# Output-norm inverse root by way of DRAM instead of the tensor engine, in a hybrid RWKV-7 and window-attention block

## The chip, the cores and the metric

One Trainium2 chip, one core. The metric is the time of one execution on the device in microseconds (us), as a median of runs. The profile is one execution with the hardware profiler on. The engines are named as the profile names them: PE is the tensor engine (PEld its weight loads), DVE the vector engine, ACT the scalar engine, POOL the gpsimd engine, SP the engine that issues most weight loads.

## What is computed

One transformer block on 512 tokens and 1024 channels: an RWKV-7 time mix (16 heads of 64 channels), window attention, two projections mixed by gates, and a convolutional feed-forward part. The change is inside the normalisation of the time mix's output:

```python
y = tm(y)                                   # (tokens, heads, 64)
mean = jnp.mean(y, axis=-1, keepdims=True)
var = jnp.mean(jnp.square(y - mean), axis=-1, keepdims=True)
y = (y - mean) * lax.rsqrt(var + GN_EPS)    # one inverse root per token and head
y = y.reshape(B, T, RWKV_DIM) * lnx_w + lnx_b
bonus = jnp.sum(rh * kh * r_k, axis=-1, keepdims=True) * vh   # one sum per token and head
y = (y + bonus.reshape(B, T, RWKV_DIM)) * g
```

Both `rsqrt(var + eps)` and the bonus sum are one number per token and head, and both must be multiplied into tiles whose partitions are channels. So each has to be spread over the 64 partitions of its head.

## The kernel before

Channels lie on the partitions and the 512 tokens in the free dimension, so that a pair of heads is one tile of 128x512. The eight pairs are worked on in a software pipeline: in round n (1 to 7) all engines run `scan` of pair n-1 (the recurrence over four chunks of 128 tokens), `scores` of pair n, and `invert` of pair n (a triangular inverse in seven levels, `lv` 0 to 6). The output of pair d = n-1 is finished inside round n. Each engine has its own program, written out in order, and semaphores join them; nothing is reordered at run time. Into the places at which PE would wait, the kernel puts pieces of independent matmuls, `fill(place)`: one piece is the three matmuls of L2026 to L2028. The table `FILL` says how many pieces each place gets; the place "scores" and the place "centred" get one each.

The steps of round n that the change touches, in the order of each engine:

- PE: the score products (L2242), `norm_var` (L2177: mean squares of the output by row, and the bonus sums beside them), one piece of filling, `turned_var` (L2228: one transpose of the deviations), transposes of v (`z`) and `bp`, `deviations` (four transposes of `ysq` into bank 6, by the helper at L2183), one piece, then the transposes of `kp`, which wait for all eight masked scores (`g_ready` n*8+8), and then `invert`.
- ACT: `norm_square`, then `deviation`: `brow` (bonus sums) copied out of PSUM at L1026 and `yrow` (the square root) at L1027, with `std_ready`.
- DVE: the masked copies `masked(n, f)` for f = 0 to 5 (L1513), `deviations` (L1501: the reciprocal of 8 columns by token; L1488: its spread over 512 columns into `ysq`), `masked` for f = 6 and 7, the value tokens (L1478, L1480), and in `invert` L1563 and L1574. At level 3 comes `scaled_output` (L1526: output times bank 6 of PSUM), at level 4 `with_bonus` (L1530), at level 5 `gated` (L1536).
- POOL: `bonus_product` (L736), a gate store (L725), `remainder` (L729), then `bonus_back`: store `brow` to DRAM (L797), wait, and two loads (L800) that read it back with each row repeated over its 64 partitions. Then the norms of the next pair's keys are loaded in the same way into `kqn` (L791), after `rstd_ps`, since `kqn` lies in the same memory as `ysq`; then the bonus product with v (L831). DVE uses `kqn` first in the next round's `scan` (L1436).

Of the kernel before, what the change touches and what calls it, by code (L numbers as in the profile page):

```python
# [28 lines left out]
F32 = mybir.dt.float32  # L29
# [3 lines left out]
ALU = mybir.AluOpType  # L33
ACT = mybir.ActivationFunctionType
AX = mybir.AxisListType.X

P = 128
# [3 lines left out]
NT = T // P  # L41
C = 128
HD = 64
PAIRS = 8
# [78 lines left out]
def build(nc, x, norm1_g, w_in, rwkv_mu, w0, w2, a0, a2, g2, k_k, k_a, r_k, lnx_w, lnx_b,  # L123
          b_qkv, attn_sink, gate_b, w_proj_a, w_proj_b, w_out, norm2_g, w_up, conv_w,
          conv_b, w_down, normf_g, out):
    with ExitStack() as ctx:
# [3 lines left out]
        def sem(name):  # L130
            return ctx.enter_context(nc.semaphore(name))


        ident = sb("ident", [P, P])
# [19 lines left out]
        eps_col = sb("eps_col", [P, 2])  # L154
# [62 lines left out]
        z = at(ZR, "z", [P, 24, T])  # L217
# [9 lines left out]
        take = taker(WR, arena_bytes)  # L227
# [14 lines left out]
        take = taker(PREP, arena_bytes)  # L242
# [9 lines left out]
        take = taker(shared, arena_bytes)  # L252
# [4 lines left out]
        take = taker(shared, shared + 10 * K)  # L257
        ysq = take("ysq", [P, T])
# [7 lines left out]
        up = take("up", [P, 2, P])  # L266
        zp = take("zp", [P, P])

        yrow = take("yrow", [P, P])
        stm = take("stm", [P, 2, P])  # L270
        rkones = take("rkones", [P, P])
        brow = take("brow", [P, P])
        lih = take("lih", [P, T], F32R)
        take = taker(KVR, PREP)
        gb = take("gb", [P, NT, 2, 2 * C])
# [46 lines left out]
        gates = nc.dram_tensor("gates_scratch", (16, P, T), F32, kind="Internal").ap()  # L322
        attn = nc.dram_tensor("attn_scratch", (P, KT, T), F32, kind="Internal").ap()
        key_rows = nc.dram_tensor("key_scratch", (P, P), F32, kind="Internal").ap()
        bonus_rows = nc.dram_tensor("bonus_scratch", (P, P), F32, kind="Internal").ap()
        wsum = nc.dram_tensor("weight_scratch", (FH, P, 4, T), F32, kind="Internal").ap()
        ps = [ctx.enter_context(nc.psum_tensor(f"ps{b}", [P, T], F32)) for b in range(8)]

# [56 lines left out]
        krow_ready = sem("krow_ready")  # L385
        krow_stored = sem("krow_stored")
        kqn_in = sem("kqn_in")
        brow_stored = sem("brow_stored")
        bonus_in = sem("bonus_in")
        product_ready = sem("product_ready")  # L390
        tanh_ready = sem("tanh_ready")
# [238 lines left out]
        def _(pool):  # L630
# [92 lines left out]
            def gate_out(t):  # L723
                pool.wait_ge(ps_free, N_GATE + t + 1)
                pool.dma_start(gates[t], gst[:, t % 2, :]).then_inc(gate_stored[t % 2], 16)  # L725

            def remainder(n):
                pool.wait_ge(n1_ready, n + 1)
                pool.tensor_tensor(n2[:, :, :, :], gb[:, :, :, 0:C], n1[:, :, :, :], ALU.subtract)\  # L729
                    .then_inc(n2_ready, 1)  # L730
# [54 lines left out]
            def by_head(rows, c):  # L785

                return rows.rearrange("(j c) t -> c j t", j=NT)[c:c + 1].to_broadcast([HD, NT, P])

            def key_norms_in(n):
                for h in range(2):  # L790
                    pool.dma_start(kqn[h * HD:(h + 1) * HD, :].rearrange("p (j t) -> p j t", j=NT),  # L791
                                   by_head(key_rows, 2 * n + h)).then_inc(kqn_in, 16)

            def bonus_back(d):

                pool.wait_ge(std_ready, d + 1)
                pool.dma_start(bonus_rows, brow[:, :]).then_inc(brow_stored, 16)  # L797
                pool.wait_ge(brow_stored, 16 * (d + 1))
                for h in range(2):
                    pool.dma_start(z[h * HD:(h + 1) * HD, d + 8, :]  # L800
                                   .rearrange("p (j t) -> p j t", j=NT),
                                   by_head(bonus_rows, h)).then_inc(bonus_in, 16)

            pool.wait_ge(krow_ready, 1)
            pool.dma_start(key_rows, krow[:, :]).then_inc(krow_stored, 16)
# [12 lines left out]
            for n in range(1, PAIRS):  # L818
                if n == PAIRS - 1:
                    for i in range(3):  # L820
                        attention_back(i)
                bonus_product(n)
                if 3 * n - 1 >= FILL_V:
                    gate_out(3 * n - 1 - FILL_V)
                remainder(n)
                bonus_back(n - 1)
                if n < PAIRS - 1:
                    pool.wait_ge(rstd_ps, n)
                    key_norms_in(n + 1)
                pool.wait_ge(bonus_in, 32 * n)  # L830
                pool.tensor_tensor(z[:, n + 7, :], z[:, n + 15, :], z[:, n + 7, :], ALU.mult)\  # L831
                    .then_inc(product_ready, 1)
                for t in (3 * n, 3 * n + 1):
                    if t >= FILL_V:
                        gate_out(t - FILL_V)
# [30 lines left out]
        def _(act):  # L866
# [156 lines left out]
            def deviation(d, bank=6):  # L1023
                act.wait_ge(var_ps, d + 1)
                if d < PAIRS - 1:
                    act.activation(brow[:, :], ps[6][:, P:2 * P], ACT.Copy)  # L1026
                act.activation(yrow[:, :], ps[bank][:, 0:P], ACT.Sqrt, bias=eps_col[:, 1:2])\  # L1027
                    .then_inc(std_ready, 1)

            og = PARAMS["bg"][0]  # L1030
# [303 lines left out]
        def _(dve):  # L1334
# [161 lines left out]
                chain(dve.tensor_scalar(krow[:, :], krow[:, :], 1e-12, None, ALU.max))  # L1496
                dve.reciprocal(krow[:, :], krow[:, :]).then_inc(krow_ready, 1)

            def deviations(d):
                dve.wait_ge(std_ps, d + 1)  # L1500
                chain(dve.reciprocal(by_token(ystd[:, :]), by_token(ps[6][:, P:2 * P])))  # L1501
                spread(ysq, ystd).then_inc(vex_ready, 1)

# [17 lines left out]

            def scaled_output(d):

                dve.wait_ge(rstd_ps, d + 1)
                dve.wait_ge(y_scaled, d + 1)
                chain(dve.tensor_tensor(ysb[:, :], ysb[:, :], ps[6][:, :], ALU.mult))  # L1526

            def with_bonus(d):
                dve.wait_ge(product_ready, d + 1)
# [156 lines left out]
            n = N_RKV + t  # L1686
# [14 lines left out]
            for n in range(1, PAIRS):  # L1701
                key, rates, factor, modified, removed, a_tilde, r_tilde, b_hat, k_hat = prepare(n)
                scan(n - 1, {("first",): [key], (0, "u"): [rates], (0, "s"): [factor],
                             (1, "u"): [modified], (1, "s"): [removed], (2, "u"): [a_tilde],
                             (2, "s"): [r_tilde], (3, "z"): [b_hat], (3, "u"): [k_hat]})
                weights(N_FILL + 3 * n)
                fill_low(3 * n - 1)
                for f in range(6):
                    masked(n, f)
                deviations(n - 1)  # L1710
                for f in range(6, 8):
                    masked(n, f)
                value_tokens(n)
                invert(n, n - 1, n < PAIRS - 1)
# [6 lines left out]
            def last_output(d):  # L1721
                dve.wait_ge(y_scaled, d + 1)
                chain(dve.tensor_tensor(ysb[:, :], ysb[:, :], ps[3][:, :], ALU.mult))
                dve.wait_ge(rstd_ps, d + 1)
                chain(dve.tensor_tensor(ysb[:, :], ysb[:, :], ps[6][:, :], ALU.mult))
                dve.tensor_tensor(tile(d), ysb[:, :], bp[:, :], ALU.add).then_inc(pair_done, 1)

# [14 lines left out]
            y_lo(1, 0, 0)  # L1742
            y_lo(1, 1, 1)
            y_lo(1, 2, 2)
            deviations(PAIRS - 1)
            last_output(PAIRS - 1)
            weights(N_PROJ + 2)
            y_lo_of(yal[:, 7, :], z[:, 7, :], yah[:, 7, :], 8)
# [258 lines left out]
        def _(pe):  # L2007
# [188 lines left out]
                                        stop=n == PAIRS - 1)  # L2196
                ins.then_inc(ss_ps, 1)

            def deviations(d):
                pe.wait_ge(vex_ready, d + 1)  # L2200
                turned(6, ysq).then_inc(rstd_ps, 1)

            def bonus(d, bank=5):
# [21 lines left out]

            def turned_var(d):
                pe.wait_ge(std_ready, d + 1)
                pe.transpose(ps[6][:, P:2 * P], yrow[:, :], ident[:, :]).then_inc(std_ps, 1)  # L2228

            def scores(n, d, fill):  # L2230

                pe.wait_ge(ops_ready, n + 1)
                if n == 0:
                    pe.wait_ge(ps_free, N_FILL - 1)
                for f in range(0, 8, 2):
                    src, j0 = (bp, kp)[f // 4], f % 4
                    if f == 6:
                        pe.wait_ge(g_ready, n * 8 + 2)
                    for j in range(j0, j0 + 2):
                        for h in range(2):  # L2240
                            hs = slice(h * HD, (h + 1) * HD)
                            ins = pe.matmul(ps[SCORE_BANK[f + h]][:, (j - j0) * 2 * C:  # L2242
                                                                  (j - j0 + 1) * 2 * C],
                                            src[hs, j * C:(j + 1) * C], ar[hs, 1 - n % 2, j, :],
                                            start=True, stop=True)
                            if j > j0:
                                ins.then_inc(g_ps, 1)
                if d is not None:
                    norm_var(d)
                fill("scores")  # L2250
                if d is not None:
                    turned_var(d)
                pe.wait_ge(g_ready, n * 8 + 3)
                turned(2, z[:, n + 16, :]).then_inc(tok_ps, 1)
                pe.wait_ge(g_ready, n * 8 + 4)
                turned(3, bp).then_inc(tok_ps, 1)
                if d is not None:
                    deviations(d)
                fill("centred")
                pe.wait_ge(g_ready, n * 8 + 8)  # L2260
                turned(1, kp).then_inc(tok_ps, 1)
# [249 lines left out]
            pe.wait_ge(yl_ready, 6)  # L2511
            for k in range(2):
                tb.low(k)
            deviations(PAIRS - 1)
            pe.wait_ge(yl_ready, 7)
            for k in range(2, 4):
                tb.low(k)
# [173 lines left out]
```

## Time and profile before

| | us |
|---|---|
| median of 3 runs | 1037.6 (1037.37 to 1037.64) |
| span of the profiled execution, first to last instruction | 1035.3 |
| PE busy | 1023.1 (99%) |
| DVE busy | 743.2 (72%) |
| ACT busy | 518.1 (50%) |
| POOL busy | 218.8 (21%) |
| one round of the pair pipeline (rounds 1 to 7 lie at about 256 to 557 us) | 42.3 |

The runs take 2.3 us more than the span, for what lies ahead of the first and behind the last instruction. A matmul's duration in the profile overlaps the next one's: what a matmul costs PE is the distance from its start to the next start (0.23 us for 128x512, against 0.39 us shown). The same is true, less strongly, on DVE and ACT.

### The profile page before, as it was taken

To read this page: it belongs to the slowest core of one execution; us is meant where nothing else is said; L and a number is where in the kernel's file an instruction comes from. 1 tells how busy PE (TensorE), PEld (TensorE's weight loads), DVE (VectorE), ACT (ScalarE), POOL (GpSimd) and SP (SyncE) were. 2 spreads that over 40 slices of the span, in tenths; PEclk is the share of its full clock that TensorE was granted. 3 is DMA by queue.
4 is the path that set the end of the run, shared out by engine and by line. 5 is a ranking of instruction groups with operands and counts; after the bars stand their busy time and mean duration, and the time that the engine had idled before them with its cause. 6 is when DMAs were issued, how large, how long until landed. Compare 5 with 4: busy or idle time off the path is not lost.

```text
span 1035.3 us, 17866 instructions
## 1 busy us (share of the span) xinstructions
PE 1023.1 (99%) x6666; PEld 825.4 (80%) x6666; DVE 743.2 (72%) x1233; ACT 518.1 (50%) x869; POOL 218.8 (21%) x290
## 2 busy tenths in 40 slices
PE   8999999999999999999999999999999999999997
PEld 6888888778777777777877888888888888888886
DVE  5334667788988878788777466357777777789786
ACT  6435766844535445344544332365445544457744
POOL 8542346220221312303220444200000000000000
PEclk9999999999999999999999999999999999999999
DMA  7874465430303313123335876713323333336663
GB/s 204 234 219 143 132 223 179 101 82 25 82 25 72 85 62 86 44 73 90 117 97 161 252 235 219 248 40 103 101 87 96 101 101 87 95 117 215 205 190 117
DMA packets 161287, 133.20 MB, mean 129 GB/s; under 512 B 32729, under 2 KB 137735, under 8 KB 161223
## 3 DMA queue, kind: packets, MB, share of 16 engines
q1 hardware_dynamic: 147552, 88.37, 29.3%
q0 software_dynamic: 13520, 43.90, 13.8%
q8 instruction: 44, 0.72, 0.3%
q14 instruction: 20, 0.16, 0.1%
q10 hardware_dynamic: 151, 0.04, 0.0%
HBM read 111.83 MB, written 20.45 MB: 128 GB/s over the span
## 4 chain that ended last, share of the span: by engine, by line
PE 95%; DVE 1%; ACT 1%; issue 1%; DMA 1%; POOL 0%; ACTq 0%; DVEq 0%; POOLq 0%
PE ps L2070 14%; PE ps L2073 14%; PE ps L2072 14%; PE ps L2026 6%; PE ps L2028 5%; PE ps L2027 5%; PE ps L2611 3%; PE ps L2612 3%; PE ps L2613 3%; PE ps L2242 3%; PE ps L2372 2%; PE ps L2393 2%; PE ps L2183 2%; PE ps L2545 1%; PE ps L2546 1%; PE ps L2547 1%
## 5 line engine op out<-in xcount | busy, mean ns | idle before, releaser
L1340 DVE TENSOR_TENSOR wlo<-raw,whi 128x1024 fp32r<-128x1024 f32 x106 | 142.2, 1341 | 126.5 <-ACT whi L874 108.6
L874 ACT ACTIVATE whi<-raw 128x1024 fp32r<-128x1024 f32 x116 | 122.8, 1059 | 128.9 <-PE ps L2073 117.2
L2070 PE MATMUL ps<-xnh,whi 128*128 128x512 f32 x336 | 130.7, 389 | 0.0
L2072 PE MATMUL ps<-xnl,whi 128*128 128x512 f32 x336 | 130.7, 389 | 0.0
L2073 PE MATMUL ps<-xnh,wlo 128*128 128x512 f32 x336 | 130.7, 389 | 0.0
L2070 PE MATMUL ps<-xh,whi 128*128 128x512 f32 x232 | 91.5, 394 | 1.0 <-DVE xl L1358 1.0
L2072 PE MATMUL ps<-xl,whi 128*128 128x512 f32 x232 | 90.4, 390 | 0.0
L2073 PE MATMUL ps<-xh,wlo 128*128 128x512 f32 x232 | 90.3, 389 | 0.0
L2026 PE MATMUL ps<-xh,whi 128*128 128x512 f32 x192 | 88.6, 462 | 0.0
L2028 PE MATMUL ps<-xh,wlo 128*128 128x512 f32 x192 | 76.0, 396 | 0.0
L2027 PE MATMUL ps<-xl,whi 128*128 128x512 f32 x192 | 75.2, 392 | 0.0
L2070 PEld LDWEIGHTS ps<-xnh,whi 128*128 128x128 f32 x336 | 63.1, 188 | 13.2
L2072 PEld LDWEIGHTS ps<-xnl,whi 128*128 128x128 f32 x336 | 63.1, 188 | 13.2
L2073 PEld LDWEIGHTS ps<-xnh,wlo 128*128 128x128 f32 x336 | 63.1, 188 | 12.9
L1076 ACT ACTIVATE xx<-ps 128x256 f16<-128x256 f32 x96 | 32.2, 383 | 68.9 <-PE ps L2279 68.1
L2070 PEld LDWEIGHTS ps<-xh,whi 128*128 128x128 f32 x232 | 43.5, 188 | 11.6 <-DVE wlo L1340 1.2
L2073 PEld LDWEIGHTS ps<-xh,wlo 128*128 128x128 f32 x232 | 43.6, 188 | 9.2
L2072 PEld LDWEIGHTS ps<-xl,whi 128*128 128x128 f32 x232 | 43.6, 188 | 8.7
L1859 DVE TENSOR_TENSOR sq<-ps,rs 128x512 f32<-128x512 f32 x44 | 30.4, 691 | 23.4 <-PE ps L2073 18.4
L736 POOL TENSOR_TENSOR z<-z,kmod 128x512 f32<-128x512 f32 x8 | 15.9, 1984 | 135.9 <-DVE kp L1469 135.9
L2028 PEld LDWEIGHTS ps<-xh,wlo 128*128 128x128 f32 x192 | 36.0, 188 | 8.1
L1593 DVE TENSOR_TENSOR yy<-ps,yy 128x256 f16<-128x256 f32 x96 | 36.2, 419 | 8.6 <-PE ps L2322 8.1
(424 smaller groups left out, 2483.0 us busy)
## 6 DMA issues: line engine op xcount, KB each, us to landing
raw<-in_w_in SPq DMA_DIRECT2D x108, 256.0 KB, 3.3
raw<-in_w_up SPq DMA_DIRECT2D x88, 256.0 KB, 3.0
wrow<-in_w_down POOLq DMA_DIRECT2D x22, 512.0 KB, 4.8
raw<-weight_scratch SPq DMA_DIRECT2D x44, 256.0 KB, 3.5
raw<-in_w_down SPq DMA_DIRECT2D x32, 256.0 KB, 2.9
weight_scratch<-wrow POOLq DMA_DIRECT2D x11, 512.0 KB, 3.4
gates_scratch<-gst POOLq DMA_DIRECT2D x16, 256.0 KB, 3.2
raw<-in_w_proj_b SPq DMA_DIRECT2D x16, 256.0 KB, 4.1
```

Source lines behind the costliest of these rows:

```text
L874: act.activation(flat(whi[:, hb]), flat(raw[:, b]), ACT.Copy).then_inc(w_hi, 1)
L1076: act.activation(dst, src, ACT.Copy).then_inc(x_ready, 1)
L1340: dve.tensor_tensor(flat(lo[:, hb]), flat(raw[:, b]), flat(hi[:, hb]).bitcast(F32), ALU.subtract).then_inc(w_lo, 1)
L1593: dve.tensor_tensor(yg, low_half(ps[2 * g][:, :], lv), yg, ALU.add)\
L2026: pe.matmul(o, whi[:, hb, k, :], self.hi(k), start=k == 0, stop=False)
L2027: pe.matmul(o, whi[:, hb, k, :], self.lo(k), start=False, stop=False)
L2028: ins = pe.matmul(o, wlo[:, hb, k, :], self.hi(k), start=False, stop=k == KT - 1)
L2070: pe.matmul(ps[bank][:, :], whi[:, hb, k, :], hi(k), start=first and k == 0, stop=False)
L2072: pe.matmul(ps[bank][:, :], whi[:, hb, k, :], lo(k), start=False, stop=False)
L2073: ins = pe.matmul(ps[bank][:, :], wlo[:, hb, k, :], hi(k), start=False, stop=last and k == kn - 1)
L2242: ins = pe.matmul(ps[SCORE_BANK[f + h]][:, (j - j0) * 2 * C: (j - j0 + 1) * 2 * C], src[hs, j * C:(j + 1) * C], ar[hs, 1 - n % 2, j, :], s ...
L2611: pe.matmul(o, h_hi, hi[:, cols], start=start, stop=False)
```

## The change

The four transposes of `ysq` and the transpose of `yrow` leave PE in rounds 1 to 7 (only the last pair, d = 7, keeps them). DVE no longer takes 8 columns and spreads them: it takes the reciprocal of the whole 128x128 tile `yrow` in place. `yrow` and `brow` become the two halves of one tile `norm_row`, which POOL stores to DRAM in one transfer of 128 KB (`rows_out`, ahead of `remainder`) and reads back in four spread loads (`rows_back`, behind `remainder`): two of the bonus sums as before, and two of the inverse roots into `ysq`. `scaled_output` multiplies by `ysq` in SBUF. The loads of the next key norms move behind the bonus product on POOL and behind `scaled_output` (semaphore `y_normed`).

```diff
-            def bonus_back(d):
+            def rows_out(d):
                 pool.wait_ge(std_ready, d + 1)
-                pool.dma_start(bonus_rows, brow[:, :]).then_inc(brow_stored, 16)
-                pool.wait_ge(brow_stored, 16 * (d + 1))
-                for h in range(2):
-                    pool.dma_start(z[h * HD:(h + 1) * HD, d + 8, :]
-                                   .rearrange("p (j t) -> p j t", j=NT),
-                                   by_head(bonus_rows, h)).then_inc(bonus_in, 16)
+                pool.wait_ge(row_inverse, d + 1)
+                pool.dma_start(norm_rows, norm_row[:, :, :]).then_inc(rows_stored, 16)
+
+            def rows_back(d):
+                pool.wait_ge(rows_stored, 16 * (d + 1))
+                for part, dst, arrived in ((1, z[:, d + 8, :], bonus_in), (0, ysq, rstd_in)):
+                    for h in range(2):
+                        pool.dma_start(dst[h * HD:(h + 1) * HD, :].rearrange("p (j t) -> p j t", j=NT),
+                                       by_head(norm_rows[:, part, :], h)).then_inc(arrived, 16)
...
+                rows_out(n - 1)
                 remainder(n)
-                bonus_back(n - 1)
-                if n < PAIRS - 1:
-                    pool.wait_ge(rstd_ps, n)
-                    key_norms_in(n + 1)
+                rows_back(n - 1)
                 pool.wait_ge(bonus_in, 32 * n)
                 pool.tensor_tensor(z[:, n + 7, :], z[:, n + 15, :], z[:, n + 7, :], ALU.mult)\
                     .then_inc(product_ready, 1)
+                if n < PAIRS - 1:
+                    pool.wait_ge(y_normed, n)
+                    key_norms_in(n + 1)
...
-            def deviations(d):
-                dve.wait_ge(std_ps, d + 1)
+            def inverse_rows(d):
+                dve.wait_ge(std_ready, d + 1)
+                dve.reciprocal(yrow, yrow).then_inc(row_inverse, 1)
...
             def scaled_output(d):
-                dve.wait_ge(rstd_ps, d + 1)
+                dve.wait_ge(rstd_in, 32 * (d + 1))
                 dve.wait_ge(y_scaled, d + 1)
-                chain(dve.tensor_tensor(ysb[:, :], ysb[:, :], ps[6][:, :], ALU.mult))
+                dve.tensor_tensor(ysb[:, :], ysb[:, :], ysq[:, :], ALU.mult).then_inc(y_normed, 1)
+                dve.wait_ge(y_normed, d + 1)
...
                 for f in range(6):
                     masked(n, f)
-                deviations(n - 1)
+                inverse_rows(n - 1)
                 for f in range(6, 8):
                     masked(n, f)
...
                 fill("scores")
-                if d is not None:
-                    turned_var(d)
                 pe.wait_ge(g_ready, n * 8 + 3)
                 turned(2, z[:, n + 16, :]).then_inc(tok_ps, 1)
                 pe.wait_ge(g_ready, n * 8 + 4)
                 turned(3, bp).then_inc(tok_ps, 1)
-                if d is not None:
-                    deviations(d)
                 fill("centred")
                 pe.wait_ge(g_ready, n * 8 + 8)
                 turned(1, kp).then_inc(tok_ps, 1)
```

## Rows read from the trace of the kernel before

**Rows 1.** Page, part 1: busy time of the engines, share of the span, instructions.

```profile
PE 1023.1 (99%) x6666; PEld 825.4 (80%) x6666; DVE 743.2 (72%) x1233; ACT 518.1 (50%) x869; POOL 218.8 (21%) x290
```

**Rows 2.** Windows, round 3: length; PE, PEld, DVE, ACT, POOL busy; granted clock; DMA.

```profile
344.70:387.00 42.30, 42.30 (x426) 32.76 (x426) 34.99 (x82) 19.17 (x38) 10.22 (x11) 1.00 0.26 71
```

**Rows 3.** Timeline, PE and its weight loads, round 3: start, length, instruction [idle before].

```profile
346.06 0.27 PE L2228 MATMUL ps<-ident,yrow 128*128 128x128 f32 x1
346.17 0.60 PE L2183 MATMUL ps<-ident,z 128*128 128x128 f32 x4
346.61 0.60 PE L2183 MATMUL ps<-ident,bp 128*128 128x128 f32 x4
347.10 0.65 PE L2183 MATMUL ps<-ident,ysq 128*128 128x128 f32 x4
347.51 0.48 PE L2026 MATMUL ps<-xh,whi 128*128 128x512 f32 x1
...
348.06 0.40 PE L2028 MATMUL ps<-xh,wlo 128*128 128x512 f32 x1
...
348.43 0.42 PEld L2183 LDWEIGHTS ps<-ident,kp 128*128 128x128 f32 x4 [0.42 <-DVE gk L1513]
...
351.52 0.41 PE L2299 MATMUL ps<-yy,n 128*128 128x64 f16 x8
```

**Rows 4.** Source line L2183, all rounds: idle of PEld until DVE's copy (us, times).

```profile
  DVE gk L1513: 2.8, 7
```

**Rows 5.** Timeline of DVE, round 3.

```profile
345.34 0.76 DVE L1513 COPY_PREDICATED gk<-causal,ps 128x512 f32<-128x512 uint32 x1
...
346.37 0.21 DVE L1501 RECIPROCAL ystd<-ps 128x8 f32<-128x8 f32 x1 [0.27 <-PE ps L2228]
346.61 0.43 DVE L1488 COPY ysq<-ystd 128x512 f32<-128x512 f32 x1
346.96 0.75 DVE L1513 COPY_PREDICATED gk<-causal,ps 128x512 f32<-128x512 uint32 x1
...
347.62 0.76 DVE L1513 COPY_PREDICATED gk<-causal,ps 128x512 f32<-128x512 uint32 x1
...
350.18 1.28 DVE L1574 TENSOR_TENSOR yy<-ps,level_mask 128x512 f16<-128x512 f32 x2
...
358.13 0.68 DVE L1526 TENSOR_TENSOR ysb<-ysb,ps 128x512 f32<-128x512 f32 x1
...
370.84 0.75 DVE L1436 SCALAR_TENSOR_TENSOR kkn<-z,par,kqn 128x512 f32<-128x512 f32 x1
```

**Rows 6.** Timeline of ACT, round 3.

```profile
345.57 0.36 ACT L1027 ACTIVATE yrow<-ps,eps_col 128x128 f32<-128x128 f32 x1
```

**Rows 7.** Source line L1497, the one 128x128 reciprocal (ns min/median/max).

```profile
L1497 DVE RECIPROCAL krow<-krow x1: 954/954/954, 197.6 to 197.6; 128x128 f32<-128x128 f32 x1
```

**Rows 8.** Timeline of POOL, round 3.

```profile
346.97 2.14 POOL L729 TENSOR_TENSOR n<-gb,n 128x1024 f16<-128x1024 f32 x1 [3.69 <-ACT n L1056]
349.05 0.56 POOL L797 DMA_DIRECT2D bonus_scratch<-brow  x1
351.16 1.27 POOL L800 DMA_DIRECT2D z<-bonus_scratch  x2 [1.55 <-DMA bonus_scratch<-brow]
```

**Rows 9.** Timelines of DVE and POOL, round 0, then DVE's same line in round 3.

```profile
222.64 0.78 DVE L1563 TENSOR_TENSOR xx<-n,first_level 128x1024 f16<-128x1024 f16 x1
...
220.71 2.16 POOL L729 TENSOR_TENSOR n<-gb,n 128x1024 f16<-128x1024 f32 x1
...
349.58 0.68 DVE L1563 TENSOR_TENSOR xx<-n,first_level 128x1024 f16<-128x1024 f16 x1
```

**Rows 10.** Source lines L797 and L791, then L791 in round 1: issue to landing.

```profile
DMA to landing us min/median/max: 1.8/1.8/3.0
...
DMA to landing us min/median/max: 4.2/4.8/6.7
...
DMA to landing us min/median/max: 4.5/5.2/6.0
```

More of the change, by code:

```diff
@@ L267, in build @@
         zp = take("zp", [P, P])
-        yrow = take("yrow", [P, P])
+        norm_row = take("norm_row", [P, 2, P])
+        yrow, brow = norm_row[:, 0, :], norm_row[:, 1, :]
         stm = take("stm", [P, 2, P])
         rkones = take("rkones", [P, P])
-        brow = take("brow", [P, P])
         lih = take("lih", [P, T], F32R)
@@ L324, in build @@
         key_rows = nc.dram_tensor("key_scratch", (P, P), F32, kind="Internal").ap()
-        bonus_rows = nc.dram_tensor("bonus_scratch", (P, P), F32, kind="Internal").ap()
+        norm_rows = nc.dram_tensor("norm_scratch", (P, 2, P), F32, kind="Internal").ap()
         wsum = nc.dram_tensor("weight_scratch", (FH, P, 4, T), F32, kind="Internal").ap()
@@ L387, in build @@
         kqn_in = sem("kqn_in")
-        brow_stored = sem("brow_stored")
+        row_inverse = sem("row_inverse")
+        rows_stored = sem("rows_stored")
+        rstd_in = sem("rstd_in")
+        y_normed = sem("y_normed")
         bonus_in = sem("bonus_in")
@@ L1025, in deviation @@
                 if d < PAIRS - 1:
-                    act.activation(brow[:, :], ps[6][:, P:2 * P], ACT.Copy)
-                act.activation(yrow[:, :], ps[bank][:, 0:P], ACT.Sqrt, bias=eps_col[:, 1:2])\
+                    act.activation(brow, ps[6][:, P:2 * P], ACT.Copy)
+                act.activation(yrow, ps[bank][:, 0:P], ACT.Sqrt, bias=eps_col[:, 1:2])\
                     .then_inc(std_ready, 1)
@@ L1497, in key_factors, with last_deviations @@
                 dve.reciprocal(krow[:, :], krow[:, :]).then_inc(krow_ready, 1)
-            def deviations(d):
-                dve.wait_ge(std_ps, d + 1)
+            def inverse_rows(d):
+                dve.wait_ge(std_ready, d + 1)
+                dve.reciprocal(yrow, yrow).then_inc(row_inverse, 1)
+            def last_deviations():
+                dve.wait_ge(std_ps, 1)
                 chain(dve.reciprocal(by_token(ystd[:, :]), by_token(ps[6][:, P:2 * P])))
@@ L1723, in last_output @@
                 chain(dve.tensor_tensor(ysb[:, :], ysb[:, :], ps[3][:, :], ALU.mult))
-                dve.wait_ge(rstd_ps, d + 1)
+                dve.wait_ge(rstd_ps, 1)
                 chain(dve.tensor_tensor(ysb[:, :], ysb[:, :], ps[6][:, :], ALU.mult))
@@ L1744, in _ @@
             y_lo(1, 2, 2)
-            deviations(PAIRS - 1)
+            last_deviations()
             last_output(PAIRS - 1)
@@ L2197, in key_sums, with last_deviations @@
                 ins.then_inc(ss_ps, 1)
-            def deviations(d):
-                pe.wait_ge(vex_ready, d + 1)
+            def last_deviations():
+                pe.wait_ge(vex_ready, 1)
                 turned(6, ysq).then_inc(rstd_ps, 1)
@@ L2227, in turned_var @@
                 pe.wait_ge(std_ready, d + 1)
-                pe.transpose(ps[6][:, P:2 * P], yrow[:, :], ident[:, :]).then_inc(std_ps, 1)
+                pe.transpose(ps[6][:, P:2 * P], yrow, ident[:, :]).then_inc(std_ps, 1)
             def scores(n, d, fill):
@@ L2513, in _ @@
                 tb.low(k)
-            deviations(PAIRS - 1)
+            last_deviations()
             pe.wait_ge(yl_ready, 7)
```

## The prediction, made before the result was known

> **What bounds the kernel now.** I read the page first. Its first part says that PE is busy for 99% of the span and DVE for 72% [rows 1]; so the reader's first thought is that work taken off PE comes off the time. But a busy PE in this profile is one whose matmuls overlap, so I went on to the stretches by round: the work repeats every 42.3 us, and in such a stretch PE shows 42.3 us busy, DVE 35.0, ACT 19.2, POOL 10.2, at full clock [rows 2]. DVE has only 7 us to spare in 42, and PE and DVE hand work to each other dozens of times in a round. What counts is who is waited for at the very place of the change. That is in the timeline of PE. There I compare the start of each group with the end of the group before it, a 128x512 matmul being worth 0.23 us and not its shown 0.39. The last filling matmul (L2028) starts at 348.06, so PE could go on at 348.29; the transposes of `kp` start at 348.43, released by DVE's `gk` copy [rows 3]. So PE waits 0.14 us here already, in spite of all the work before. It is so in every round: the weight load in front of these transposes stood idle for 2.8 us in 7 times, 0.4 each, as in the round shown [rows 4] (the weight load can otherwise run ahead of its matmul, so its idle time is longer than the loss). The copy it waits for is f = 7, which began at 347.62 [rows 5], and DVE ran without a pause from `deviations` on. At this place the round is set by DVE, not by PE.

> **The change, part by part.**

> *PE, work removed.* `turned_var` holds PE from 346.06 to 346.17, 0.11 us; the four `ysq` transposes from 347.10 to 347.51, 0.41 us; between them, after the `bp` transposes (which take 0.44 us as those of `z` do and so end at 347.05), is a wait of 0.05 us [rows 3]. Together 0.57 us a round, 4.0 us in seven rounds. If this were the path, the gain would be 4.0 us. But the next thing PE needs is `g_ready` 8. PE would come to it at 348.29 - 0.57 = 347.72 and stand until DVE has finished f = 7. So what counts is only how much earlier f = 7 is done.

> *DVE, one operation for two.* Before: the copy f = 5 starts at 345.34 and the next copy could follow 0.66 us later (the distance of f = 6 and f = 7), at 346.00. Instead come a wait for PE, the reciprocal of 8 columns and the spread, and f = 6 starts at 346.96 [rows 5]. That detour costs 0.96 us. After: the reciprocal of 128x128 waits for `yrow`, which ACT ends at 345.57 + 0.36 = 345.93 [rows 6], some 0.05 us of signalling later 345.98; so it isn't what is late, and the reciprocal starts at about 346.00. Its duration is the question. The kernel has exactly one such operation, L1497, same shape, SBUF to SBUF: 0.954 us [rows 7]. An instruction here starts about 0.08 us before its forerunner ends (346.61 + 0.43 = 347.04 against 346.96 [rows 5]). So f = 6 starts at 346.00 + 0.95 - 0.08 = 346.87, against 346.96: 0.09 us earlier, say 0.10. Bounds: without any overlap and with the start at 346.05, f = 6 starts at 347.00, 0.04 us later than now; at the other end, if it cost only what the reciprocal of 8 columns costs, 0.21 us [rows 5], f = 6 would start at 346.13, and then PE would be what sets the pace: it gains 0.57 + 0.14 = 0.71 us. I take the row of the same shape, since it differs in nothing but the data.

> [...] The row shows 954 ns for 128 elements a partition [rows 7]. [...]

> *PE again.* After `kp` the sequence of PE is as before, only 0.10 us earlier: `kp`, a piece of filling, L2303, two pieces, and L2299 at 351.52, which needs both `yy` of DVE, done at 350.18 + 1.28 = 351.46 [rows 3, 5]. Both chains hang on f = 6 and f = 7 and move together. Nothing later in the round gets shorter, and the filling is the same in number. So a round gains 0.10 us; seven gain 0.7 us.

> *ACT.* `brow` and `yrow` are written as before: 0.

> *POOL, the store.* It moves ahead of `remainder` and waits for the reciprocal, done at 346.95. It is issued at about 347.0 and holds POOL 0.56 us [rows 8]; behind it stands `remainder`, which now runs from 347.56 to 349.70 rather than 346.97 to 349.11. Its result (`n2_ready`) is wanted by PE only at the end of `invert`, near 366: 17 us of cover, cost 0. One contact remains: `remainder` would still run when DVE starts L1563 at 349.48. In round 0 the two overlapped and L1563 took 0.78 instead of 0.68 us [rows 9]. This would put the second `yy` 0.10 us later, to where it is now, 351.46, while PE, 0.10 us earlier, wants it four half-width matmuls after 351.42, at about 351.54. Hidden; with that cover gone it costs up to 0.1 us a round, the whole gain.

> *The transfers.* The store is 128 KB instead of 64. Bounds: 1.8 us, the median of 64 KB, and 3.0, the slowest of the seven [rows 10]. It lands at 348.9 to 350.1, plus 0.3 until POOL goes on (349.05 + 1.8 = 350.85 against 351.16 [rows 8]). `remainder` ends at 349.70 anyway, so I take 349.75 for the start of `rows_back`. The four loads are issued 0.63 us apart, as bonus and key loads are now: the inverse roots, third and fourth, at 351.0 and 351.6. The pattern of four loads in a row is that of today, in which the third and fourth are the key loads: median 4.8 us, at most 6.7 anywhere and 6.0 in the rounds, in round 1 [rows 10]. They land at 356.4, or at 357.0 if the third takes 6.0. DVE wants them for `scaled_output` at 358.13, less 0.10: 358.03 [rows 5]. So 1.0 to 1.6 us are left, and the new wait costs 0. If it did not hold, what is queued behind it on DVE is the next level's mask (L1582), for which PE waits: each microsecond of lateness would be a microsecond of the round.

> *Key norms, moved.* They are issued after the bonus product and after `scaled_output`, at 358.03 + 0.68, say 358.8, and 0.63 us later. With up to 6.7 us they land by 366.1; `kkn` wants them at 370.84 [rows 5, 10]. Cost 0, with 4.7 us to spare. Queued behind them on POOL is the gate store, 2 us later than now; its buffer is rewritten a round later. The bonus loads are issued 1.4 us earlier than now (349.75 against 351.16 [rows 8]), so the product is ready earlier than now and `with_bonus` doesn't wait.

> *Sum.* 7 x (-0.10) = -0.7 us against the profiled execution's span of 1035.3; what lies around it (2.3 us) doesn't change. 1037.6 - 0.7 = 1036.9 us. The four microseconds of transposes turn into a longer wait of PE at `kp`: some 0.6 us a round instead of 0.14.

> **Rivals.**

> *The work off PE comes off the time (faster).* It needs f = 7 to be done early enough, that is, a reciprocal under about 0.35 us. For it speaks that PE is the engine that the page calls full. Against it: the 0.95 us of L1497. It would gain up to 0.71 x 7 = 5.0 us: 1032.6. A halfway case (the reciprocal at 0.6 us) gains 0.45 x 7 = 3.1: 1034.5. Chance 0.11 in all.

> *The inverse roots come late (slower).* Place: DVE before L1526. Point from which it decides: the fourth load lands after 358.03, 1.6 us later than I expect. If all four loads took the slowest time seen, 6.7, it would land at 351.6 + 6.7 = 358.3 and cost 0.3 x 7 = 2 us. If besides the store of double size took double, 3.6 us, loads would start at 350.9 and the cost is 1.4 x 7 = 10 us: 1047. For it: the store took 3.0 us once [rows 10], so other traffic can disturb these transfers. Against it: the time between store and use is 11 us and only 9.4 are needed. Chance 0.14, mostly with a cost of 2 to 4 us: 1039.6 to 1041.6.

> *DVE gains nothing or loses a little.* The reciprocal at full distance, or L1563 stretched by POOL without cover: 0.04 to 0.14 us a round, 0.3 to 1.0 us: 1037.9 to 1038.6. Inside what I call no change; it belongs to the 0.75 of my forecast's neighbourhood.

> **How the numbers follow.** The bound between a change and none is 0.2%, 2.1 us, about what a measurement of this kernel can tell. Forecast with its small variants: 0.75, from 1035.9 to 1038.6 by the bounds of DVE's term (-0.10, +0.04, +0.14 a round, and as much again on the good side). The range reaches half-way into each rival: low 1035.0, high 1039.3. Faster by over 0.2%: 0.11. Slower: 0.14. Same: 0.75.

> **What the profile after would show.** Right: L1497's duration on the new reciprocal, 0.95 us, seven times; PE's wait before the `kp` transposes grown from 0.14 to about 0.6 us in the starts; rounds of 42.2 us; no idle time of DVE before `scaled_output`; key loads landing 4 us or more ahead of `kkn`. Wrong if rounds shrink by 0.5 us or more (then the reciprocal is cheap, or DVE didn't set the place), or if DVE stands idle at L1526 behind a transfer.

## The result, and the profile after

The changed kernel takes 1043.1 us (median of 5 runs, 1042.6 to 1043.4) against 1037.6: 1.0054 times as long, with a 95% interval of 1.0042 to 1.0065. 1036.9 was forecast, with a range of 1035.0 to 1039.3. It is slower by 5.5 us, outside the range and on the side that had a chance of 0.14; and the rival that held that chance, late inverse roots, isn't what happened.

The page, whose lines answer to [rows 1]:

```profile
span 1041.4 us, 17810 instructions
PE 1022.3 (98%) x6631; PEld 823.8 (79%) x6631; DVE 752.9 (72%) x1226; ACT 516.8 (50%) x869; POOL 225.8 (22%) x304
```

PE works a little less, as it should, and DVE is busy for 10 us more, though it has fewer instructions. The stretch of round 3, as in [rows 2]:

```profile
347.00:389.85 42.85, 41.91 (x417) 32.29 (x415) 36.21 (x81) 19.07 (x38) 11.40 (x13) 1.00 0.32 77
```

A round takes 42.85 us instead of 42.3, and DVE is busy for 36.2 of them instead of 35.0. It doesn't stand idle more: something makes its instructions longer. (Round 3 is one of the mild ones: from DVE's L1348 in one round to the same line in the next pass 42.9 us, but 43.9 in round 2.) The timeline of DVE in round 3 shows which ones; this round's clock stands 2.35 us behind that of [rows 5] (f = 5 begins at 347.69 instead of 345.34):

```profile
347.69 0.74 DVE L1525 COPY_PREDICATED gk<-causal,ps 128x512 f32<-128x512 uint32 x1
...
348.32 0.94 DVE L1509 RECIPROCAL norm_row<-norm_row 128x128 f32<-128x128 f32 x1
349.18 0.75 DVE L1525 COPY_PREDICATED gk<-causal,ps 128x512 f32<-128x512 uint32 x1
...
351.77 1.29 DVE L1576 TENSOR_TENSOR xx<-n,first_level 128x1024 f16<-128x1024 f16 x1
...
356.22 0.68 DVE L1563 TENSOR_TENSOR wlo<-raw,whi 128x512 fp32r<-128x512 f32 x1
...
358.52 1.16 DVE L1563 TENSOR_TENSOR wlo<-raw,whi 128x512 fp32r<-128x512 f32 x1
...
361.07 0.68 DVE L1538 TENSOR_TENSOR ysb<-ysb,ysq 128x512 f32<-128x512 f32 x1
```

The reciprocal takes 0.94 us and f = 6 begins at 349.18 - 2.35 = 346.83 (346.87 was forecast). `scaled_output` (L1538) has no wait for a transfer in front of it: the inverse roots are there. But L1576 (L1563 in the kernel before: the masks of level 0) takes 1.29 us instead of 0.68, and the second half of the low weights (L1563 in this kernel, at level 2) takes 1.16 instead of 0.68, while the first half, the same instruction at level 1, takes 0.68. What else went on at those times is in the timeline of POOL:

```profile
349.80 0.54 POOL L801 DMA_DIRECT2D norm_scratch<-norm_row  x1 [4.19 <-DVE norm_row L1509]
350.35 2.15 POOL L732 TENSOR_TENSOR n<-gb,n 128x1024 f16<-128x1024 f32 x1
352.43 1.26 POOL L808 DMA_DIRECT2D z<-norm_scratch  x2
353.69 1.23 POOL L808 DMA_DIRECT2D ysq<-norm_scratch  x2
357.84 1.29 POOL L836 TENSOR_TENSOR z<-z 128x512 f32<-128x512 f32 x1 [2.92 <-DMA z<-norm_scratch]
```

The reader is to compare ends. POOL's remainder ends at 350.35 + 2.15 = 352.50, L1576 at 351.77 + 1.29 = 353.06: 0.56 us later. POOL's bonus product ends at 359.13, the weight half at 359.68: 0.55 us later. In round 2 (DVE, then POOL)

```profile
307.89 2.33 DVE L1576 TENSOR_TENSOR xx<-n,first_level 128x1024 f16<-128x1024 f16 x1
```

```profile
307.51 2.15 POOL L732 TENSOR_TENSOR n<-gb,n 128x1024 f16<-128x1024 f32 x1
```

the remainder ends at 309.66 and L1576 at 310.22: 0.56 again. All 15 of these instructions that start beside POOL (eight L1576, seven L1563) end 0.54 to 0.57 us after it, whether 0.2 or 1.8 us of POOL's operation were left at their start. So they aren't slowed in proportion; by these ends they stand until POOL is done, and what they lose is the overlap less 0.12 us (0.68 - 0.56). A wait for POOL's result isn't the reason: the program has none there, and the waits of DVE for a transfer, further down, show as idle time in front of an instruction of the usual length. Both read two tiles in SBUF; instructions of DVE that read one operand in PSUM lie beside POOL's operations too and keep their length (L1488, `vp<-vsum,ps`, 0.69 us from 351.16; f = 6 and 7 in [rows 5], beside the remainder of [rows 8], 0.75 and 0.76). That DVE's instructions with two SBUF sources are held, and until when, the 15 ends show; what holds them isn't shown. The prediction had not weighed this.

PE, before the transposes of `kp` in round 3, answering to [rows 3]:

```profile
349.72 0.40 PE L2041 MATMUL ps<-xh,wlo 128*128 128x512 f32 x1
350.62 0.66 PE L2196 MATMUL ps<-ident,kp 128*128 128x128 f32 x4 [0.50 <-DVE gk L1525]
```

It could go on at 349.72 + 0.23 = 349.95 and loses 0.67 us, which costs nothing new: the copy it waits for is on time.

### The profile page after: what moved, and what is told of

Read it like the earlier page. It is cut to its first block, busy times and chain, and to the rows that moved or that the text cites. A ratio compares the mean times of both kernels' runs of the same rounds, so it can differ in the third digit from the quotient of the medians.

```text
span 1041.4 us, 17810 instructions
## 1 busy us (share of the span) xinstructions
PE 1022.3 (98%) x6631; PEld 823.8 (79%) x6631; DVE 752.9 (72%) x1226; ACT 516.8 (50%) x869; POOL 225.8 (22%) x304
## 4 chain that ended last, share of the span: by engine, by line
PE 88%; DVE 6%; issue 3%; DMA 2%; ACT 1%; POOL 0%; SPq 0%; DVEq 0%; POOLq 0%; ACTq 0%
PE ps L2083 14%; PE ps L2086 14%; PE ps L2085 14%; PE ps L2039 4%; PE ps L2041 4%; PE ps L2040 4%; PE ps L2620 3%; PE ps L2622 3%; PE ps L2621 3%; PE ps L2381 2%; PE ps L2255 2%; PE ps L2402 2%; PE ps L2556 1%; PE ps L2554 1%; PE ps L2555 1%
## 5 line engine op out<-in xcount | busy, mean ns | idle before, releaser
L1348 DVE TENSOR_TENSOR wlo<-raw,whi 128x1024 fp32r<-128x1024 f32 x106 | 140.5, 1326 | 127.6 <-ACT whi L882 108.6
L1606 DVE TENSOR_TENSOR yy<-ps,yy 128x256 f16<-128x256 f32 x96 | 36.2, 419 | 8.7 <-PE ps L2331 8.0
```

Of the source, the lines that this page charges most:

```text
L1348: dve.tensor_tensor(flat(lo[:, hb]), flat(raw[:, b]), flat(hi[:, hb]).bitcast(F32), ALU.subtract).then_inc(w_lo, 1)
L1606: dve.tensor_tensor(yg, low_half(ps[2 * g][:, :], lv), yg, ALU.add)\
```

## The experiments

**The two collisions, one by one.** Theory: the loss is DVE waiting for POOL's tensor operations, which the change moved. Rivals: the transfers, the reciprocal, or PE's longer wait before `kp`. First, only the product is held back until DVE's weight half at level 2 is over:

```diff
                 pool.wait_ge(bonus_in, 32 * n)
+                pool.wait_ge(w_lo, N_FILL + 3 * n + 2)
                 pool.tensor_tensor(z[:, n + 7, :], z[:, n + 15, :], z[:, n + 7, :], ALU.mult)
```

> The changed kernel, but the bonus product on POOL also waits until DVE has finished the second half of the low weights at level 2, as a product that starts after that did in the kernel before. Theory (two DVE reads from SBUF wait for POOL's running tensor operation, and run in full when it ends): the level-2 weight halves take 0.68 us again in all rounds instead of 1.1 to 1.2, the masks of level 0 stay at 1.3 to 2.3 us; a round gains 0.25 to 0.5 us, in all 1.8 to 3.4: 1039.7 to 1041.3 us. Rival (the loss comes from the longer chain of transfers or the reciprocal): 1043.1 us, and the halves take 0.68 only by chance.

Measured: 1041.3 us, 1.0036 times the kernel before (1.0022 to 1.0051), 1.8 us less than the changed kernel. That is the upper end of what was expected. All 32 weight halves take 0.68 us; L1577, the level-0 mask, is as long as it was (1.3 to 1.5 us in six rounds, 2.3 in round 2). The theory holds for this part of the loss.

Second, the store goes back behind the remainder:

```diff
-                rows_out(n - 1)
                 remainder(n)
+                rows_out(n - 1)
                 rows_back(n - 1)
```

> The changed kernel, with the store of the rows behind the remainder on POOL instead of ahead of it, as in the kernel before. Theory: the remainder ends before DVE needs two SBUF reads, so L1576 takes 0.68 us in every round; the loads start about 1.7 us later, so the bonus product starts at about 356.8 on the clock of round 3 and misses the level-2 halves too (0.68 us); the inverse roots land around 358.1 to 358.5 and DVE waits 0.1 to 0.5 us for them. 1037 to 1040.5 us. Rival (transfers): DVE waits 1 us or more a round for the roots, over 1043 us. Rival (reciprocal or the idle time of PE in front of the kp transposes is the loss): 1043 us with no operation stretched.

Measured: 1039.6 us (1.0027; 1.0017 to 1.0037). L1576 takes 0.68 us in all seven rounds (0.69 at most), and so do the weight halves. But this version meets the rival of the prediction; DVE waits for the roots in four of seven rounds, 3.1 us in all:

```profile
DVE ysb L1538 <- DMA ysq<-norm_scratch: 3.1, 4, 1.6
```

So the store can't stay where it was: it starts 1.3 to 1.6 us later in these four rounds than in the changed kernel, counted from the reciprocal's start, and that is too late there (rounds 3 and 5, 1.57 and 1.55 us later, have no wait). `scaled_output` itself has become one of the instructions that POOL can hold, since it now reads the inverse roots from SBUF and not from PSUM: in this version it ends 0.54 to 0.56 us after POOL's product in three rounds, though it loses under 0.04 us by it. Third, both operations are put where DVE has no instruction with two SBUF sources, and the loads follow the store at once:

```diff
                 rows_out(n - 1)
-                remainder(n)
                 rows_back(n - 1)
                 pool.wait_ge(bonus_in, 32 * n)
+                pool.wait_ge(w_lo, N_FILL + 3 * n + 2)
...
                     key_norms_in(n + 1)
-                for t in (3 * n, 3 * n + 1):
-                    if t >= FILL_V:
-                        gate_out(t - FILL_V)
+                if 3 * n >= FILL_V:
+                    gate_out(3 * n - FILL_V)
+                pool.wait_ge(w_lo, N_FILL + 3 * n + 3)
+                remainder(n)
+                if 3 * n + 1 >= FILL_V:
+                    gate_out(3 * n + 1 - FILL_V)
```

> The changed kernel with both POOL operations put where DVE has no operation with two SBUF sources: the product after the level-2 half, the remainder after the level-5 half, loads back directly behind the store. Theory: L1576 and all weight halves at 0.68 us, roots early, no wait anywhere new; the 0.1 us a round that the prediction forecast remains: 1036.9 us, 1036.2 to 1038. Rivals: if reciprocal, PE's longer wait or the transfers were the loss, about 1043 us.

Measured: 1036.1 us, 0.9988 of the kernel before (0.9978 to 0.9998), 7 us less than the changed kernel. The reciprocal, the four loads and PE's wait are all still in it. Its level-0 masks and weight halves (source lines; ns min/median/max; the 817 is round 0, which the edit leaves alone):

```profile
L1579 DVE TENSOR_TENSOR xx<-n,first_level x8: 683/686/817, 222.7 to 517.7; 128x1024 f16<-128x1024 f16 x8
...
L1566 DVE TENSOR_TENSOR wlo<-raw,whi x32: 680/682/685, 226.9 to 530.8; 128x512 fp32r<-128x512 f32 x32
```

This is the forecast of 1036.9, within a microsecond, for the change without the collisions (and just below the 1036.2 that this run's expectation had as its lower end). Its rounds, from L1351 to L1351, take 42.14 us against 42.25 in the kernel before (L1340 to L1340): 0.12 less each, 0.8 us in seven, where 0.7 was forecast. No run puts POOL's operations of the kernel before into the same gaps, so it isn't shown that all of the gain is the change's.

**A collision alone, with nothing of the change.** The kernel before gets one wait on POOL:

```diff
+                pool.wait_ge(g_ready, n * 8 + 8)
                 remainder(n)
                 bonus_back(n - 1)
```

> The kernel before with one wait added: POOL's remainder waits for DVE's last masked copy (f = 7), nothing of the change. Theory: it then runs from about 348.4 to 350.5 on the clock of round 3, L1563 (masks of level 0) is held until its end and takes 0.9 + 0.56, about 1.5 us instead of 0.68; PE, whose slack there is some 0.1 to 0.2 us, loses 0.6 to 0.7 a round; with the store and loads 1.4 us later the product starts near 358.0 and touches scaled_output at most a little: 1041 to 1043 us. Rivals (transfers, reciprocal, PE's wait): POOL has slack, so no change, 1037.6 us.

Measured: 1042.3 us (1.0047; 1.0031 to 1.0064), inside 1041 to 1043. DVE and POOL in round 3:

```profile
350.92 1.57 DVE L1564 TENSOR_TENSOR xx<-n,first_level 128x1024 f16<-128x1024 f16 x1
```

```profile
349.80 2.13 POOL L729 TENSOR_TENSOR n<-gb,n 128x1024 f16<-128x1024 f32 x1 [5.16 <-DVE gk L1514]
```

349.80 + 2.13 = 351.93, and 350.92 + 1.57 = 352.49: 0.56 us after POOL's end. L1501 of [rows 5], ahead of the wait, starts at 347.73 in this run, 1.36 us later than there, so the remainder runs 349.80 - 1.36 - 346.97 = 1.5 us later than in [rows 8]. POOL, idle for four fifths of the time, costs 4.9 us by being busy 1.5 us later. (The bonus product comes later by it too, but of its neighbours only one weight half, in round 3, is longer, by 0.12 us.)

The same run has the control for the operand in PSUM. `scaled_output` of the kernel before reads PSUM. In round 4 it starts with 0.58 us of POOL's product still to run:

```profile
403.37 0.68 DVE L1527 TENSOR_TENSOR ysb<-ysb,ps 128x512 f32<-128x512 f32 x1
```

```profile
402.67 1.28 POOL L832 TENSOR_TENSOR z<-z 128x512 f32<-128x512 f32 x1 [3.06 <-DMA z<-bonus_scratch]
```

With two operands in SBUF it would have taken 1.1 us by the figures above. It takes 0.68 and ends 0.10 us after POOL.

**What the work off PE is worth.** The prediction says that DVE sets the pace before `kp`, so that PE's 0.57 us a round buy nothing unless the reciprocal is short. Two edits of the last version ("gaps") test it, alone and together: five transposes of the identity given back to PE after those of `bp` (results unused), and a reciprocal of only 8 of the 128 columns (the others stay square roots, so what these two kernels return is not the block's output).

```diff
                 turned(3, bp).then_inc(tok_ps, 1)
+                if d is not None:
+                    pe.wait_ge(std_ready, d + 1)
+                    for j in range(5):
+                        pe.transpose(ps[6][:, j % 4 * P:(j % 4 + 1) * P], ident[:, :], ident[:, :])
...
-                dve.reciprocal(yrow, yrow).then_inc(row_inverse, 1)
+                dve.reciprocal(norm_row[:, 0, 0:8], norm_row[:, 0, 0:8]).then_inc(row_inverse, 1)
```

> The version with both POOL operations in the gaps (1036.07 us, measured), with five transposes of the identity given back to PE at the place of the removed ones, results unused. Theory (DVE sets this place, PE waits there anyway): PE stood 0.49 us and more idle before the kp transposes, five transposes take 0.52 us, so at most 0.1 us a round is lost: 1036.1 to 1036.8 us. Rival (the work off PE is what the change gains): 0.52 x 7 = 3.6 us slower, 1039.7 us.

> The version with both POOL operations in the gaps, but only 8 of the 128 columns of the rows are inverted, so that DVE's reciprocal takes about 0.2 us instead of 0.94 (the other columns go through as square roots). Theory: f = 6 starts some 0.7 us earlier, and PE, with its work removed, takes over as what sets the pace: a round gains 0.5 to 0.6 us, in all 3.5 to 4.4: 1031.7 to 1032.6 us. Rival (reciprocal hidden): 1036.1 us.

> The short reciprocal (8 of 128 columns inverted, 1031.6 us) with the five transposes of the identity given back to PE. Theory: now PE is what sets the pace at this place, so what was free next to the full reciprocal costs nearly all of its 0.52 us a round: 3 to 3.6 us in all, 1034.6 to 1035.2 us. Rival (PE's work is never on the path here): 1031.6 us.

| | reciprocal 128x128 (0.94 us) | reciprocal 128x8 (0.18 us) |
|---|---|---|
| transposes removed | 1036.1 | 1031.6 |
| five transposes given back | 1036.2 | 1035.0 |

With the full reciprocal the transposes are free (0.2 us in seven rounds); with a short one they cost 3.4 us. The runs were not taken side by side; each against its own runs of the kernel before, they are 1.3, 6.1 (upper row), 1.5 and 2.1 us (lower row) faster, by which the transposes cost nothing and 4.0 us. The PE timelines of the upper row show the same. With the full reciprocal PE stands before `kp`:

```profile
347.16 0.40 PE L2044 MATMUL ps<-xh,wlo 128*128 128x512 f32 x1
348.05 0.66 PE L2199 MATMUL ps<-ident,kp 128*128 128x128 f32 x4 [0.49 <-DVE gk L1528]
```

347.16 + 0.23 = 347.39, so it loses 0.66 us there (0.14 before [rows 3]). With the short one it goes straight on, 0.23 us after:

```profile
345.67 0.40 PE L2044 MATMUL ps<-xh,wlo 128*128 128x512 f32 x1
345.90 0.60 PE L2199 MATMUL ps<-ident,kp 128*128 128x128 f32 x4
```

**Another place for the inverse.** Can the short reciprocal's 1031.6 us be had with all of the work done? First POOL, with a power of -1, in the gaps version (DVE's reciprocal is taken out):

```diff
                 pool.wait_ge(std_ready, d + 1)
+                pool.tensor_tensor(yrow, yrow, minus_one[:, 0:1].to_broadcast([P, P]), ALU.pow)\
+                    .then_inc(row_inverse, 1)
```

> The version with both POOL operations in the gaps, with the inverse taken by POOL as a power of -1 (128x128) instead of by DVE. DVE's chain then loses the 0.94 us altogether. Theory: if POOL's power takes up to 3 us, the roots still come in time (they had 2 us to spare in the gaps version) and the round is as in the short reciprocal, a little faster: 1031.5 to 1032.5 us. If the power takes 5 us or more, DVE waits for the roots before scaled_output by what exceeds 3 us, and the gain is gone at 4 us. Rival (reciprocal hidden): 1036.1 us.

Measured: 1174.4 us (1.132; 1.130 to 1.1345; median of three runs, a fourth took 3562.8 us, for which nothing here shows a reason), a miss. The power takes 20.7 us where there was room for about 3 (lines of POOL; busy us, mean ns, idle before):

```profile
L802 POOL TENSOR_TENSOR norm_row<-norm_row,minus_one 128x128 f32<-128x128 f32 x7 | 145.2, 20748 | 20.3 <-ACT norm_row L1042 20.3
```

Then ACT, as an exponential of a logarithm, with no reciprocal at all, in all rounds but the last pair's output:

```diff
+                if d < PAIRS - 1:
+                    chain(act.activation(yrow, ps[bank][:, 0:P], ACT.Ln, bias=eps_col[:, 1:2]))
+                    act.activation(yrow, yrow, ACT.Exp, scale=-0.5).then_inc(std_ready, 1)
+                    return
                 act.activation(yrow, ps[bank][:, 0:P], ACT.Sqrt, bias=eps_col[:, 1:2])\
                     .then_inc(std_ready, 1)
```

> The version with both POOL operations in the gaps, with the inverse root taken by ACT alone, as exp(-0.5 ln(var + eps)), and no reciprocal on DVE. DVE's chain loses 0.94 us as in the short reciprocal; ACT gains an activation and a table load (1.28 us) between the two, so that the roots are ready some 0.5 us later than with DVE and the copy of the scores (n1) 1.6 us later, just when DVE's L1576 would now want it. Theory: between the short reciprocal (1031.6 us) and 0.3 us a round more, 1031.6 to 1034. If the roots now come late, or ACT's delay costs more than the reciprocal gave, 1035 to 1037.

Measured: 1035.2 us, 0.9982 of the kernel before (0.9973 to 0.9992); the fastest kernel here that leaves nothing out, but above the 1031.6 to 1034 expected, in the case named as ACT's delay costing more. The table load (L1039) between the two activations holds ACT's copy of the scores back, and PE waits for that now:

```profile
345.31 1.28 ACT L1039 ACT_TABLE_LOAD   x1
346.60 0.31 ACT L1039 ACTIVATE norm_row<-norm_row 128x128 f32<-128x128 f32 x1
346.82 1.04 ACT L1070 ACTIVATE n<-gb 128x1024 f16<-128x1024 f32 x1
```

```profile
PE ps L2044 <- ACT n L1070: 2.3, 7, 0.3
```

The last run moves that copy (`score_copy`, which stood behind `deviation`) between logarithm and exponential:

```diff
+                    ln = act.activation(yrow, ps[bank][:, 0:P], ACT.Ln, bias=eps_col[:, 1:2])
+                    ln.then_inc(act_chain, 1)
+                    chain.k += 1
+                    score_copy(d + 1)
+                    act.wait_ge(act_chain, chain.base + chain.k)
+                    act.activation(yrow, yrow, ACT.Exp, scale=-0.5).then_inc(std_ready, 1)
...
-                score_copy(n)
```

> The version with the inverse root on ACT (1035.2 us), with ACT's copy of the scores put between the logarithm and the exponential. Theory: PE no longer waits 0.33 us a round for the copy (gain up to 2.3 us), but the roots are ready 0.95 us later, so that the loads land at about 357.3 on the clock of that kernel's round 3 while DVE wants them at 356.9: 0.2 to 0.6 us a round of the new wait. Sum 1033 to 1037 us; DVE's wait for a transfer before scaled_output shows in the trace.

Measured: 1047.0 us (1.0102; 1.0085 to 1.0119; four runs from 1045.3 to 1049.6), a second miss: 1033 to 1037 was expected. The wait of PE for the copy is gone, and the roots are late in all seven rounds, by up to 3.9 us (waits of DVE):

```profile
DVE ysb L1547 <- DMA ysq<-norm_scratch: 11.3, 7, 3.9
```

I had expected 0.2 to 0.6 us a round. In rounds 3 and 5 it is 0.3 and 0.2. The 3.9 and 2.8 us of rounds 1 and 4 are those in which the store itself took long: behind it POOL waits 3.5 and 2.9 us instead of 1.7; and the slowest of the four loads landed 6.5 and 6.1 us after its issue there, against 4.8 and 4.7 in rounds 3 and 5. What slowed these transfers isn't shown.

```profile
268.16 1.24 POOL L807 DMA_DIRECT2D z<-norm_scratch  x2 [3.54 <-DMA norm_scratch<-norm_row]
...
399.61 1.27 POOL L807 DMA_DIRECT2D z<-norm_scratch  x2 [2.91 <-DMA norm_scratch<-norm_row]
```

In round 2 (2.2 us) POOL started the store late: the roots were ready at 310.01 + 0.31 = 310.32, the store began at 311.57. The same late start in round 2 is in the changed kernel, 306.89 with the reciprocal done at 305.38; it made that round the worst, with the mask of 2.33 us. What holds POOL there is not settled. So the rival of the prediction is a real one. The changed kernel doesn't meet it: in round 3 its fourth load is issued at about 354.3 and lands 4.7 us later at most, at 359.0, while DVE wants it at 361.07.

## Why the prediction was wrong

- *What bounds the place: right.* DVE sets the pace before `kp`; PE's wait there grew from 0.14 us to 350.62 - 349.95 = 0.67, where about 0.6 was forecast. The four runs of the table show it from both sides (the short reciprocal gained 6.1 us on its own runs of the kernel before, where the rival had up to 5.0).
- *The reciprocal: right.* 0.92 to 0.95 us in the seven rounds, against 0.95 from [rows 7]. f = 6 came 0.13 us earlier, 0.09 to 0.10 was forecast.
- *The transfers: right.* The store of 128 KB took 1.9 to 2.0 us to land (1.8 to 3.0 were the bounds), the loads 4.3 to 5.1. The roots came in time and no wait for them shows. They had less to spare than it looks: two versions that start the store later lose 3.1 and 11.3 us to just this wait. That other traffic made the store of 3.0 us in [rows 10] long, as the rival has it, isn't shown: in the 3.15 us from its start the kernel before moved 26 GB/s, 0.082 MB, of which 0.066 are the store's own. The moved key loads cost nothing: in round 3 they land by 367.8, and `kkn` starts at 373.76.
- *"POOL, the store": the step that failed first.* It said of the remainder and L1563: "Hidden; with that cover gone it costs up to 0.1 us a round". The overlap was taken as 349.70 - 349.48 = 0.22 us. But POOL's store began 0.54 us after the reciprocal's end, not the 0.05 that the prediction allowed, so that the remainder ended at 350.15 on that clock, and the overlap with L1576 was 0.73 us (1.77 in round 2). The mask was 0.61 us longer (1.65 in round 2) instead of 0.10. [rows 9] had the figure in it already: there the overlap was 0.23 us and the instruction, at 222.64 + 0.78 = 223.42, ended 0.55 us after POOL's 222.87. For an overlap of 0.22 us the 0.10 was even right (0.22 - 0.12). But I read it as a cost of contact and took it as a bound; it was a point on a line that grows with every tenth of a microsecond of overlap.
- *"so the product is ready earlier than now and `with_bonus` doesn't wait": the step that was missing.* I checked the moved product against the one that waits for it and not against what runs beside it. It came 1.1 us earlier against DVE's clock (357.84 - 2.35 = 355.49, against 356.60 in the kernel before), and out of the time just behind the second weight half into it. In the kernel before, the half (DVE) was over at 356.52 when the product (POOL) began:

```profile
355.84 0.68 DVE L1550 TENSOR_TENSOR wlo<-raw,whi 128x512 fp32r<-128x512 f32 x1
```

```profile
356.60 1.28 POOL L831 TENSOR_TENSOR z<-z 128x512 f32<-128x512 f32 x1 [2.93 <-DMA z<-bonus_scratch]
```

In the changed kernel the half is held for 0.48 us in round 3. Holding the product back gave 1.8 us.
- *The rival for "slower"* named the wrong mechanism, so the range ended at 1039.3 for want of the right one. Nearly alone, the remainder's collision costs 4.9 us, measured in the kernel before.

The sum by the experiments: the changed kernel less both collisions is 1036.1 us, a gain of 1.3 us on its own runs of the kernel before (1037.4; by the interval 0.2 to 2.3), where 0.7 was forecast; the collisions put 7.0 us on top. The two measured one by one, 4.9 and 1.8 us, make 6.7 of it.

## What to carry to other kernels

When an operation of POOL moves, in either direction, lay its new span over DVE's timeline and look for instructions with two SBUF sources: here each of the 15 that started inside it, 0.68 us long alone, ended 0.54 to 0.57 us after POOL's end, however long POOL still had to run. Look also for instructions whose operand a change moves from PSUM to SBUF: `scaled_output` came onto that list so, and ended 0.54 to 0.56 us after POOL in three rounds. This POOL is idle for 78% of the time and still wasn't free; waits that put it into the gaps that DVE leaves (here on DVE's weight halves) took back the 7 us. And work taken off the "99% busy" PE was worth only what the release of its next wait moved, 0.2 us in seven rounds with the full reciprocal and 3.4 with the short one: find that release first.

## What was not expected of the hardware

```profile
340.38 1.22 DVE L1340 TENSOR_TENSOR wlo<-raw,whi 128x1024 fp32r<-128x1024 f32 x1
```

```profile
340.92 1.81 POOL L736 TENSOR_TENSOR z<-z,kmod 128x512 f32<-128x512 f32 x1 [16.46 <-DVE kp L1469]
```

- POOL's power: 20.7 us for 128x128, against 0.94 us for DVE's reciprocal of the same tile; DVE's of 128x8 took 0.18.
- From the end of DVE's reciprocal to the start of the store that waits for it on POOL passed 0.54 us in round 3 of the changed kernel, and 1.5 us in round 2.
